# Expert down weights as seven consecutive rows per partition

### What does this kernel compute?

```python
def swiglu_2(x, wg, wu, wd):
    return (jax.nn.silu(x @ wg) * (x @ wu)) @ wd

def moe_swiglu(x, router, wg, wu, wd):
    ...
    for e in range(N_EXPERTS):          # 8; wg, wu: 1024 x 3584, wd: 3584 x 1024
        y = y + gate[:, e:e + 1] * swiglu_2(t, wg[e], wu[e], wd[e]).astype(jnp.float32)
```

### What does the change do?

The 896 down rows of a stretch are given to the partitions as seven consecutive rows each. The first transfer takes rows 0 to 3 of every partition (one run of 16 KB each), the second rows 4 to 6 (one run of 12 KB each); the third transfer goes. To match, all seven stationary groups of a sweep take gate and up columns with a step of seven.

```diff
-        EX_LOADS = [16] * (N_PIECES - 1) + [32]
+        EX_LOADS = [16] * N_PIECES
...
                 place(4)
-                sp.dma_start(pieces[4].rearrange("p (q n) -> p q n", q=2),
-                             down[bass.ds(f0, ET_A * P), :].rearrange("(q p s) n -> p q (s n)", q=2, s=2))\
-                  .then_inc(ex_loaded[4], 16)
+                w_rows = down[bass.ds(f0, EW), :].rearrange("(p s) n -> p (s n)", s=ET)
+                sp.dma_start(pieces[4], w_rows[:, 0:ET_A * D]).then_inc(ex_loaded[4], 16)
                 place(5)
-                sp.dma_start(pieces[5][:, 0:2 * D].rearrange("p (s n) -> p s n", n=D),
-                             down[bass.ds(f0 + ET_A * P, 2 * P), :].rearrange("(p s) n -> p s n", s=2)).then_inc(ex_loaded[5], 16)
-                sp.dma_start(pieces[5][:, 2 * D:3 * D], down[bass.ds(f0 + (ET - 1) * P, P), :]).then_inc(ex_loaded[5], 16)
+                sp.dma_start(pieces[5], w_rows[:, ET_A * D:ET * D]).then_inc(ex_loaded[5], 16)
...
-                    w_pairs = w[:, :, 0:(ET - 1) * P].rearrange("p k (q n s) -> p k q s n", q=ET // 2, s=2)
+                    w_of = w.rearrange("p k (n s) -> p k s n", s=ET)
                     for f in range(ET):
-                        w_f = w_pairs[:, :, f // 2, f % 2] if f < ET - 1 else w[:, :, f * P:(f + 1) * P]
+                        w_f = w_of[:, :, f]
```

### What does the profiler show before the change?

How to read it: one execution, slowest core, us unless ns; L and a number is a source line. 1 busy time by engine, 2 the same in 40 slices (tenths; PEclk the granted TensorE clock), 3 DMA queues, 4 the chain that set the end, 5 groups by cost and what they waited for, 6 DMA issues and landing times.

```text
span 2659.0 us, 84044 instructions
## 1 busy us (share of the span) xinstructions
PE 2586.5 (97%) x39420; PEld 2100.5 (79%) x39420; DVE 1202.7 (45%) x1940; ACT 357.9 (13%) x757; POOL 18.5 (1%) x28
## 2 busy tenths in 40 slices
PE   8999999999999999999999999999999999999997
PEld 5779767698599467895667975659999899899996
DVE  2668866488688523786258764450000000000011
ACT  2210014100000012100151001430000101000000
POOL 1000000000000000000000000000000000000000
PEclk9999999999999999999999999999999999999999
DMA  7345422645454523455434544339999999999996
GB/s 211 123 137 186 144 95 97 214 160 175 146 177 163 191 95 127 160 176 176 139 114 156 163 173 143 141 138 407 410 411 410 412 410 411 410 412 410 412 410 274
DMA packets 269645, 619.49 MB, mean 233 GB/s; under 512 B 12278, under 2 KB 128252, under 8 KB 257052
## 3 DMA queue, kind: packets, MB, share of 16 engines
q1 hardware_dynamic: 266480, 606.13, 61.3%
q0 software_dynamic: 2400, 10.09, 1.3%
q10 hardware_dynamic: 588, 0.63, 0.1%
HBM read 615.76 MB, written 1.05 MB: 232 GB/s over the span
## 4 chain that ended last, share of the span: by engine, by line
PE 84%; DMA 12%; DVE 2%; SPq 1%; issue 1%; ACT 0%; DVEq 0%; ACTq 0%
PE ps L1249 25%; PE ps L2008 10%; PE ps L1306 10%; DMA ring<-in_moe_w_down 10%; PE ps L1139 8%; PE ps L2023 7%; PE ps L1150 5%; PE ps L1342 3%; PE ps L1436 2%; DMA ring<-in_moe_w_up 2%; PE ps L1914 1%; PE ps L1882 1%; PE ps L1731 1%; PE ps L1990 1%; SPq L605 1%; PE ps L1969 1%
## 5 line engine op out<-in xcount | busy, mean ns | idle before, releaser
L2008 PE MATMUL ps<-arena,ring 128*64 128x80 f32 x14336 | 512.0, 233 | 20.4 <-DMA ring<-in_moe_w_up 11.8
L2008 PEld LDWEIGHTS ps<-arena,ring 128*64 128x64 f32 x14336 | 501.4, 138 | 29.0 <-issue 13.0
L3041 DVE TENSOR_TENSOR arena<-arena,ps 128x320 f32<-128x320 f32 x64 | 28.5, 446 | 682.7 <-PE ps L2008 682.7
L1139 PE MATMUL ps<-xT,ring 128*128 128x256 f32 (+2 forms) x960 | 212.8, 380 | 3.1 <-DMA ring<-in_fox_w_in 1.3
L1249 PE MATMUL ps<-arena 128*64 128x128 f32 x3520 | 211.6, 273 | 0.0
L1139 PEld LDWEIGHTS ps<-xT,ring 128*128 128x128 f32 (+2 forms) x960 | 177.2, 186 | 37.0 <-issue 8.0
L1249 PE MATMUL ps<-xT,ring 128*64 128x128 f32 x3520 | 202.6, 273 | 0.0
L1249 PE MATMUL ps<-arena,ring 128*64 128x128 f32 x3520 | 201.9, 273 | 0.0
L1249 PEld LDWEIGHTS ps<-arena 128*64 128x64 f32 x3520 | 196.7, 137 | 0.0
L1249 PEld LDWEIGHTS ps<-xT,ring 128*64 128x64 f32 x3520 | 193.9, 137 | 3.1 <-issue 2.8
L1249 PEld LDWEIGHTS ps<-arena,ring 128*64 128x64 f32 x3520 | 194.4, 137 | 0.0
(11 more groups left out here) (499 smaller groups left out, 2831.0 us busy)
## 6 DMA issues: line engine op xcount, KB each, us to landing
ring<-in_moe_w_gate SPq DMA_DIRECT2D x64, 1792.0 KB, 19.9
ring<-in_moe_w_up SPq DMA_DIRECT2D x64, 1792.0 KB, 20.4
ring<-in_moe_w_down SPq DMA_DIRECT2D x32, 2048.0 KB, 21.2
ring<-in_ffn_w_gate_up SPq DMA_DIRECT2D x44, 1024.0 KB, 5.1
ring<-in_ffn_w_gate_up SPq DMA_DIRECT2D x88, 512.0 KB, 7.1
arena<-in_moe_w_down SPq DMA_DIRECT2D x32, 1024.0 KB, 19.1
ring<-in_ffn_w_down SPq DMA_DIRECT2D x55, 512.0 KB, 6.3
ring<-in_ffn_w_down SPq DMA_DIRECT2D x25, 1024.0 KB, 4.9
```

The lines of the kernel that those rows point to most:

```text
L1139: ins = pe.matmul(o, lhsT=w[:, k, c0:c0 + m], rhs=rhs[:, k, :], start=(k == 0), stop=(k == kt - 1))
L2008: ins = pe.matmul(ps[h, bank, c0:c0 + CAP], lhsT=w_f[:, k, h], rhs=xe[:, 4 * kh + k, :], start=(kh == k == c0 == 0), stop=(kh == 1 and k = ...
L3041: dve.tensor_tensor(hid_e[:, c0 * CAP:(c0 + n) * CAP], silu_e[:, c0 * CAP:(c0 + n) * CAP], ps[:, bank, 0:n * CAP], ALU.mult).then_inc(hid_ ...
```

### How fast was the old version?

| | before |
|---|---|
| median of three runs | 2663.59 us |
| the profiled execution, its own time | 2660.84 us |
| span of its trace | 2659.0 us |
| granted tensor clock, mean share of full speed | 0.996 |
| tensor engine (PE) busy | 2586.5 us, 97% |
| stationary loads (PEld) busy | 2100.5 us, 79% |
| data moved | 619.49 MB in 269645 packets |
| of these packets, under 8 KB | 257052 |

### What happened to the run time?

New time over old: 1.1132, so slower.

The kernel takes 2964.01 us after the change (median of four runs, 2963.42 to 2964.65) against 2662.93 us before: 301 us more, a ratio of 1.1132 (95% interval 1.1113 to 1.1151). The profiled execution has a span of 2962.4 us at a granted tensor clock of 0.997, where the kernel before had 0.996, so the clock is not part of the story.

A forecast was written before the change was run, and what follows sets the result against it. The prediction took weight traffic to bound the expert stage, with bytes unchanged. Fewer down packets summed to 3.3 us, one piece alone said zero, and it took 2 us off, giving 2661 us, range 2650 to 2685.

The forecast's parts named there:

- the price of a stationary load at a step of seven: Expert-stage sweeps: loads take 138 ns at step two against 137 ns contiguous; nothing shown for seven, no cost in the forecast.
- The rival: Expert-stage sweeps: the step of seven makes loads set a pace 1.25 times as slow, near 2705 us; chance about a quarter.
- the same 28 us a stretch: Expert stage, slower case: a stretch's length once sweeps take 20 us at a pace 1.25 times as slow.
- the stage was bound by its traffic before: Expert stage: weight transfers at 407 to 412 GB/s set the time, sweeps start when transfers land, and bytes stay the same.
- the little room: Tensor engine, expert stage: 24.0 us of a 26.7 us stretch are busy, before the small work between experts.
- The gain of the longer runs: Down transfers, expert stage: half the packets, each costing about 6.5 ns beyond its bytes; 2 us taken as the gain.
- a sum of 3.3 us: Down transfers: 16 packets fewer per queue save 0.10 us per stretch, 3.3 us over 32 stretches.
- The prediction's other reading: Four-row down piece: 5.12 us, 410 GB/s in 8 KB runs, against 409 for an up piece; alone it says zero gain.

### Why was the prediction wrong?

The prediction was 2661 us, in a range of 2650 to 2685 us; the kernel took 2964.01 us, so it missed the range and the sign. The stage in question works through 32 stretches of 896 hidden features each. In a stretch the tensor engine makes four sweeps of matmuls over gate and up weights, 448 in all, and then two down products; each matmul has a load of 64 stationary columns, and the change gave the loads of the sweeps a step of seven floats from column to column.

- **The step that failed: the price of a stationary load at a step of seven, taken as nothing.** The prediction saw loads of 138 ns at a step of two beside 137 ns contiguous, and let the likeliest case have no price for seven. With the step of seven alone, and every transfer as before, the kernel took 2965.64 us: that is the whole loss, and so the slower load is the main cause of the outcome. The load of 64 columns went from 138 to 215 ns, and the sweeps' matmuls from one every 34.4 ns to one every 59.3 ns.
- **Why two data points misled.** Loads run under matmuls. Steps of one and two both showed the matmuls' pace, 34.4 ns for 80 moving columns; matmuls of 128 columns in an earlier layer, with equally long contiguous loads, stood 54.5 ns apart, the same 0.43 ns a column. What the load itself costs was hidden under that. Equal durations said "not the bottleneck at these steps", and were read as "the step is free". In a kernel whose seven column groups took the steps one to seven side by side, the paces were 34.4, 34.4, 43.8, 59.4, 57.5, 58.8 and 60.0 ns. From a step of three on they go with the number of 16-byte pieces of the buffer that 64 columns touch (16 and 32 at steps one and two, 48 at three, 64 at every larger step), at 0.90 to 0.94 ns a piece.
- **The rival was named and under-sized.** The prediction's way to the slower side was the right mechanism: loads that set the pace in an engine with little room. It was given a pace 1.25 times as slow, 2705 us and a chance of a quarter; the factor was 59.3 over 34.4, 1.72. Its sum was also short of a term: it left out the small work between experts, 7.35 us each time, which lies on the path once the tensor engine is the limit. With it, the same 28 us a stretch would have given 955 us for the stage in place of 858, about 2760 us for the kernel (an estimate from these figures). The Trainium skill (Advanced Engine Details and Errata, SBUF Cachelines) says that at least two hits on a 16-byte line are needed to absorb the latency of the memory; the traces agree, with 34.4 ns at a step of two (two columns to a line) and 59.4 ns at four (one). The Trainium skill (SBUF — State Buffer, the note on cachelines in the section on the DMA port swizzle) gives 4 floats as the distance that is free; here a step of three floats already costs 43.8 ns and one of four the full 59.4 ns, and the measurement decides.
- **What bounds the stage.** That the stage was bound by its traffic before was right, and so was the little room: a stretch had 26.8 us (11.01 MB of weights at 411 GB/s), and 24.0 us of it were matmuls by their busy time. After the change the sweeps' 26.58 us and the down products' 7.74 us make 34.32 us, well past it. The transfers then waited for buffers, at 287 to 341 GB/s in place of 410. The small work between two experts, 7.35 us each time, lay behind the transfers before and now lies on the path. 32 stretches and 8 of those are 1157 us against 858 us: 299 of the 301 us.
- **The gain of the longer runs** was right in kind: the prediction took 2 us, out of a sum of 3.3 us for half as many down packets. With the new down transfers alone, and the stationary columns as before, the kernel took 2658.28 us beside 2663.13 us, a ratio of 0.9983 (0.9974 to 0.9993), 4.5 us with 1.9 to 6.9 us as bounds. Both figures lie in the interval. The prediction's other reading lies outside it: that a down piece in runs of 8 KB moved no faster than an up piece in runs of 3.5 KB, so that nothing is to be had. In the kernel after, this gain has no place, since its sweeps wait for no transfer (0.0 us idle).

Not settled: whether the price counts 16-byte pieces, or grows with the distance and stops at 16 bytes for another reason. Every step from one to seven gives the same for both. Nor was it tried what a load at steps one and two would take with no matmul above it, or how the 4.5 us divide between longer runs and one transfer fewer in each stretch.

### What carries over to other kernels?

A change of layout that makes a transfer's runs longer moves the stride to another reader: cost that reader first, and at the new stride, not at a milder one. Two equal durations of an operation that overlaps another show only that it doesn't set the pace; before trusting them, ask how much it may grow until it is the one that sets the pace, here from 34.4 ns to 38 ns at most (the 26.8 us of a stretch less 7.75 us of down products and 7.35/4 us of small work, over 448 matmuls). For float32 stationary columns, a step of two was free under matmuls of 80 columns, a step of three cost 27% and a step of four or more about 70%. Under the matmuls of 128 columns, 54.5 ns apart, a load at 59.3 ns would stick out by 9% only; that is an estimate, and no run has it.

### What did the runs show of the hardware?

- The pace that stationary loads set depends on the step only up to 16 bytes: 34.4 ns a matmul at 4 and 8 bytes, 43.8 ns at 12, and 59.4, 57.5, 58.8 and 60.0 ns at 16, 20, 24 and 28 bytes.
- With contiguous loads of 64 columns the pace follows the columns that move: 34.4 ns at 80, 54.5 ns at 128.
- The price of the step does not come from transfers that land meanwhile: in the last stretch, with 0 GB/s of transfers in a 10 us window, 173 matmuls were done, against 172 with 313 GB/s in an earlier one, and the sweeps took the same 26.75 us.
- Runs of 12 and 16 KB go as single packets: with them 8497 packets had 8 KB or more (260941 less 252444), where the runs of 8 KB had given 12593 (269645 less 257052), and the number of all packets fell by 8704. Both counts are 305 above the runs of that length in the down transfers, 8192 and 12288. Of the 8704, 512 are packets under 512 B (12278 less 11766), which is 16 for each of the 32 transfers that went. A packet more or less was worth little here: half of the down packets and those 32 transfers were worth 4.5 us of 2663.
